# An expert's second gate/up matrix loaded as one transfer instead of two halves

### What does this kernel compute?

```python
def hier_moe(h, w_rg, b_rg, w_re, b_re, w_gate, w_up, w_down):
    ...
    # w_gate, w_up: 32 experts x 2048 x 512; w_down: 32 experts x 512 x 2048, float32
    y = jnp.zeros((N, D), jnp.float32)
    for e in range(N_EXPERTS):
        a = jax.nn.silu(hf @ w_gate[e]) * (hf @ w_up[e])
        y = y + gates[:, e:e + 1] * (a @ w_down[e]).astype(jnp.float32)
    return y.astype(h.dtype).reshape(B, T, D)
```

### What was edited?

The second matrix of experts 4 to 29 is loaded by one transfer of 4096 KB, issued when the previous expert's gate and up product is complete. Its arrival is now counted on the semaphore of its ring slot, and TensorE waits for both matrices ahead of the first of the 64 matmuls, where before it waited for the second half of the second matrix ahead of the 33rd. The last two experts' quarters are as before, but for the wait of their second quarter, which went to the count of its own quarter.

```diff
@@ -52,9 +52,8 @@
 
 GU_WORDS = KT * 2 * FE
 SLOT = KT * FE
-LEAD_SLOT = (0, 3, 2, 1)
 GATE_SLOT, UP_SLOT, DOWN_SLOT = (0, 0, 2, 1), (1, 3, 3, 2), (2, 1, 0, 3)
-LEAD_FILL, DOWN_FILL, ROUND_FILLS = (1, 1, 2, 2), (1, 1, 2, 2), (2, 2, 2, 2)
+GATE_FILL, UP_FILL, DOWN_FILL = (1, 2, 2, 3), (1, 1, 2, 3), (1, 2, 3, 3)
 EARLY_FILLS = (2, 2, 4, 2)
 HEAD, TAIL = 4, 4
 ROUNDS = (NE - HEAD - TAIL) // 4
@@ -508,11 +507,11 @@
             def weights(e, m):
 
                 first, second = (up_part, gate_part) if m == 1 else (gate_part, up_part)
+                slots = (UP_SLOT[m], GATE_SLOT[m]) if m == 1 else (GATE_SLOT[m], UP_SLOT[m])
                 sp.wait_ge(wd_used, 4 * e - 4)
-                first(e, m, 0, KT, ring_in[LEAD_SLOT[m]])
-                for h in range(2):
-                    sp.wait_ge(gu_used, 4 * e - 2 + 2 * h)
-                    second(e, m, 8 * h, 8 * h + 8, up_in[h])
+                first(e, m, 0, KT, ring_in[slots[0]])
+                sp.wait_ge(gu_used, 4 * e)
+                second(e, m, 0, KT, ring_in[slots[1]])
                 down_whole(e, m, ring_in[DOWN_SLOT[m]])
 
             with sp.Fori(0, ROUNDS) as j:
@@ -526,7 +525,7 @@
                     sp.wait_ge(wd_used, 4 * (e - 2) + c + 1)
                     gate_part(e, m, 4 * c, 4 * c + 4, gate_in[e % 2][c])
                 for c in range(4):
-                    sp.wait_ge(gu_used, 4 * (e - 1) + (3 if c == 1 else c + 1))
+                    sp.wait_ge(gu_used, 4 * (e - 1) + c + 1)
                     up_part(e, m, 4 * c, 4 * c + 4, up_in[c])
                 if e == NE - 2:
                     down_whole(e, m, ring_in[DOWN_SLOT[m]])
@@ -852,7 +851,7 @@
                         pe.wait_ge(first_in, 32)
                         pe.wait_ge(ring_in[3], 32)
                 else:
-                    pe.wait_ge(up_in[c], 16 * (e - 1 if e < HEAD or c < 2 else e - NE + 5))
+                    pe.wait_ge(up_in[c], 16 * (e - 1 if e < HEAD else e - NE + 5))
                 pe.wait_ge(gate_in[e % 2][c], 16 * (e // 2 + (e % 2) if e < HEAD else e - NE + 4))
 
             def early_down(e, q):
@@ -862,15 +861,12 @@
                     else:
                         pe.wait_ge(down_in[e % 2], 64 * (e // 2 + e % 2))
 
-            def ring_gate_up(n, m, rounds, c):
-                if c == 0:
-                    r = LEAD_SLOT[m]
-                    pe.wait_ge(ring_in[r], 16 * (ROUND_FILLS[r] * rounds + LEAD_FILL[m] + EARLY_FILLS[r]))
-                pe.wait_ge(up_in[c // 2], 16 * (n - 1))
+            def ring_gate_up(m, rounds):
+                pe.wait_ge(ring_in[GATE_SLOT[m]], 16 * (3 * rounds + GATE_FILL[m] + EARLY_FILLS[GATE_SLOT[m]]))
+                pe.wait_ge(ring_in[UP_SLOT[m]], 16 * (3 * rounds + UP_FILL[m] + EARLY_FILLS[UP_SLOT[m]]))
 
             def ring_down(m, rounds):
-                r = DOWN_SLOT[m]
-                pe.wait_ge(ring_in[r], 16 * (ROUND_FILLS[r] * rounds + DOWN_FILL[m] + EARLY_FILLS[r]))
+                pe.wait_ge(ring_in[DOWN_SLOT[m]], 16 * (3 * rounds + DOWN_FILL[m] + EARLY_FILLS[DOWN_SLOT[m]]))
 
             def pair(i, m0, rounds=None, first=False, ahead=True, last=False, over=None):
 
@@ -890,8 +886,8 @@
                                 pe.wait_ge(first_in, 48 * (2 * over + s + 1) + 32)
                         elif last or rounds is None:
                             early_gate_up(n, c)
-                        elif c % 2 == 0:
-                            ring_gate_up(n, m, rounds, c)
+                        elif c == 0:
+                            ring_gate_up(m, rounds)
                         rows_by_gate_up(s, m, 4 * c, 4 * c + 4, first and s == 1).then_inc(gu_used, 1)
                     if first and s == 1:
                         pe.wait_ge(dst_ready, 2)
```

### What did one profiled run look like?

How to read it: one execution, slowest core, us unless ns; L and a number is a source line. 1 busy time by engine, 2 the same in 40 slices (tenths; PEclk the granted TensorE clock), 3 DMA queues, 4 the chain that set the end, 5 groups by cost and what they waited for, 6 DMA issues and landing times.

```text
span 1323.9 us, 15403 instructions
## 1 busy us (share of the span) xinstructions
PE 1240.6 (94%) x6286; PEld 686.6 (52%) x6286; DVE 350.8 (26%) x715; ACT 119.9 (9%) x242; POOL 134.1 (10%) x183
## 2 busy tenths in 40 slices
PE   9999999999999999988999999999999989989974
PEld 7777777777755445434443444434444544434421
DVE  5699974001342111120101011020101111010206
ACT  3100014000310000000000000000000000000022
POOL 6111394000000100000000000000000000000000
PEclk9999999999999999999999999999999999999998
DMA  9344424664579999999999999999999999999997
GB/s 289 136 151 149 142 96 147 248 254 159 210 281 416 409 429 426 427 430 430 427 430 431 430 430 425 429 429 428 430 429 433 428 430 427 428 428 427 424 422 264
DMA packets 77807, 465.26 MB, mean 351 GB/s; under 512 B 7263, under 2 KB 49375, under 8 KB 52243
## 3 DMA queue, kind: packets, MB, share of 16 engines
q1 hardware_dynamic: 71808, 455.36, 83.9%
q0 software_dynamic: 5392, 7.87, 2.0%
q10 hardware_dynamic: 571, 1.53, 0.3%
HBM read 457.20 MB, written 20.80 MB: 361 GB/s over the span
## 4 chain that ended last, share of the span: by engine, by line
PE 55%; DMA 42%; DVE 1%; ACT 0%; issue 0%; DVEq 0%; POOL 0%; SPq 0%; POOLq 0%
DMA arena<-in_w_up_dram 30%; PE bank L839 21%; PE bank L648 21%; DMA arena<-in_w_gate_dram 10%; PE bank L831 4%; PE bank L915 4%; DMA arena<-expert_rows 1%; PE bank L612 1%; PE bank L727 1%; DMA arena<-in_w_out_dram 1%; PE bank L596 1%; PE bank L745 0%; DVE arena L1464 0%; DVE arena L1476 0%; PE bank L581 0%
## 5 line engine op out<-in xcount | busy, mean ns | idle before, releaser
L839 PE MATMUL bank<-arena,xT 128*64 128x512 f32 x2040 | 456.5, 606 | 44.7 <-DMA arena<-in_w_up_dram 35.8
L839 PEld LDWEIGHTS bank<-arena,xT 128*64 128x64 f32 x2040 | 149.7, 140 | 348.9 <-issue 287.8
L648 PE MATMUL bank<-arena 128*128 128x288 f32 x1152 | 283.9, 408 | 0.0
L648 PEld LDWEIGHTS bank<-arena 128*128 128x128 f32 x1152 | 219.1, 191 | 63.5 <-issue 3.2
L915 PE MATMUL bank<-arena,aT 128*64 128x512 f32 x1024 | 228.7, 599 | 17.8 <-ACT aT L1129 15.2
L831 PEld LDWEIGHTS bank<-x1w,x1r 128*128 128x128 f32 x1536 | 173.9, 192 | 26.3 <-issue 25.2
L831 PE MATMUL bank<-x1w,x1r 128*128 128x128 f32 x1536 | 180.0, 277 | 0.9 <-ACT x1r L1094 0.9
L915 PEld LDWEIGHTS bank<-arena,aT 128*64 128x64 f32 x1024 | 72.5, 137 | 153.5 <-issue 138.7
L1495 DVE TENSOR_TENSOR a_sb<-sl_sb,bank 128x256 f32<-128x256 f32 x32 | 19.5, 608 | 476.0 <-ACT sl_sb L1127 476.0
L1658 POOL DMA_INDIRECT expert_rows<-ysb,cur_d x31 | 30.2, 973 | 836.7 <-DVE ysb L1515 809.9
L1240 DVE SCALAR_TENSOR_TENSOR arena<-arena,wdw 128x256 f32<-128x256 f32 x240 | 104.4, 514 | 0.1
(11 more groups left out here) (283 smaller groups left out, 446.5 us busy)
## 6 DMA issues: line engine op xcount, KB each, us to landing
arena<-in_w_down_dram SPq DMA_DIRECT2D x27, 4096.0 KB, 29.9
arena<-in_w_up_dram SPq DMA_DIRECT2D x41, 2048.0 KB, 20.7
arena<-in_w_gate_dram SPq DMA_DIRECT2D x19, 4096.0 KB, 26.7
arena<-in_w_gate_dram SPq DMA_DIRECT2D x16, 2048.0 KB, 20.5
arena<-in_w_up_dram SPq DMA_DIRECT2D x7, 4096.0 KB, 26.9
arena<-in_w_in_dram SPq DMA_DIRECT2D x11, 2048.0 KB, 8.1
arena<-in_w_gate_dram SPq DMA_DIRECT2D x19, 1024.0 KB, 9.7
arena<-in_w_out_dram SPq DMA_DIRECT2D x8, 2048.0 KB, 8.6
```

The costliest lines, as they stand in the source:

```text
L648: last = pe.matmul(ps[bank][:, 0:NTOK], wsl[a][:, k, cc * P:(cc + 1) * P], rhs[:, k, :], start=(n == 0), stop=(n == KT - 1))
L839: mm = pe.matmul(ps[4 + s][BLK * h:BLK * (h + 1), :], xgT[:, k, BLK * s:BLK * (s + 1)], w[:, :, 256 * h:256 * (h + 1)], start=(k == 0), st ...
```

### How long did it take before?

| what | value |
|---|---|
| median of 3 runs | 1323.94 us (1323.87 to 1324.67) |
| the profiled execution | 1325.73 us, span 1323.9 us |
| mean granted TensorE clock | 0.985 of full speed |
| TensorE matmul busy | 1240.6 us, 94% of the span |
| DMA, mean over the span | 351 GB/s, 465.26 MB |
| chain of work that ended last | PE 55%, DMA 42% |
| TensorE idle before L839 (gate and up) | 44.7 us in all, 35.8 us of it for loads of w_up |

### What happened to the run time?

About level: a run takes 0.17% more time than it did.

| what | before | after |
|---|---|---|
| median | 1325.43 us (1323.49 to 1327.9, 20 runs) | 1327.24 us (1325.6 to 1332.1, 20 runs) |
| ratio to the kernel before | 1 | 1.0017 (95%: 1.001 to 1.0023) |
| the profiled execution, its span | 1325.73 us, 1323.9 us | 1327.55 us, 1325.4 us |

The change costs 0.17%, about 2.3 us (1.3 to 3.0 us). The ratio is estimated from all runs and is not the quotient of the two medians. Each column has twenty runs; the three told of before, with a median of 1323.94 us, are among those of the first column.

A forecast was written before the change was run, and what follows sets the result against it. The prediction took the kernel as bound by weight transfers from about 390 us to the end of the expert loads. It summed 1323.9 + 2.5 (gap) - 1.8 (fewer packets) = 1324.6 us, range 1320.5 to 1329.0.

The forecast's parts named there:

- Bound by the transfers, so a later start of TensorE costs nothing: From about 390 us to the last expert loads: gate and up start about 4.9 us later per expert, at no cost.
- A gap at the loop's first expert that is not made up later, 2.5 us: At expert 4, its second matrix issued whole only near 471 us: the loading queue runs empty, costing 2.5 us.
- Fewer packets give back 1.8 us: Over the 26 changed experts: fewer, larger packets save 0.07 us per expert, 1.8 us in all.
- No gap in steady state, with 4.2 us to spare: At later experts: the next second matrix is issued 4.2 us before the queue would be empty, so no gap.
- A transfer's start takes longer than that margin, 1350 us: Strongest counter-case, all 26 experts: a transfer's start exceeds the 4.2 us margin, 1 us of gap each, 1350 us in total.

### Why was the prediction nearly right, and which term was not?

The main cause of the measured 0.17% is one hole, a stretch of about 3 us without a transfer in the loading queue, at the first expert of the loop (expert 4). Each expert loads a first, a second and a down matrix in turn. Expert 4's second matrix may now be issued only when expert 3's whole gate and up product is done, at 470.06 us, and the queue had begun no packet of a weight load since about 468 us. Three runs show it. With the changed kernel's expert 4 alone put back to halves, the ratio to the kernel before was 1.0002 (0.9993 to 1.0011). With expert 4's first half alone held back in the kernel before, it was 1.0022 (1.0013 to 1.0031). With its whole second matrix held back to 482.12 us, it was 1.0119 (1.0104 to 1.0134).

- "Bound by the transfers, so a later start of TensorE costs nothing." Right. Between 540 and 1260 us the queue moved 305.35 MB after the change and 305.19 MB before, though gate and up of each expert start only when the whole second matrix is in. That the last fetch of expert rows is issued at 1290.61 us in place of 1283.28 us is not the cause either: with only expert 4 back in halves it was still issued 4 us late, and the time was that of before.
- "A gap at the loop's first expert that is not made up later, 2.5 us." Right in place and mechanism, a little short in size: 455 to 540 us moved 409 GB/s in place of 424, which is 3.0 us of transfer. (The 2.5 us were an estimate below the 3.6 us from which it started, not a sum.) The price is close to one to one: the kernel before with the first half held back lost 3.0 us of transfer there and was 0.22% (2.9 us) slower, with the whole matrix held back 16.5 us and 1.19% (15.8 us).
- "Fewer packets give back 1.8 us." This is the step that failed. It was worked out from a stretch with quarter transfers that moved 420 GB/s against 429 later, as if the packets made the difference. With 3309 packets fewer between 540 and 1260 us the queue moved the same bytes to within 0.2%. Expert 7's down matrix landed 2.3 us later than in the kernel before, expert 26's also 2.3 us, where a saving of 0.07 us per expert would have brought it to 1.0 us; in between it stayed within 1.8 to 2.5 us, in one trace of each kernel. The term was zero as far as these traces tell, and the sum should have been 1323.9 + 3.0, which is a ratio of 1.0023. That is the upper end of the measured 1.001 to 1.0023.
- "No gap in steady state, with 4.2 us to spare." Right, and nearly to the number. At the expert from which it was estimated, the first matrix went out at 838.11 us and landed near 859.9 us; the second was issued at 855.85 us, 4.1 us before that. At experts 5 to 29 this margin was 4.0 to 6.4 us, and at expert 4 it was missing: the second matrix was issued 0.8 us after the first had landed.
- "A transfer's start takes longer than that margin, 1350 us." It did not come: on the empty queue the first packet began at 471.02 us, 0.96 us after the issue.

The stated range, 1320.5 to 1329.0 us, holds the time with the packets' term or without it, so that it held says nothing for that term.

Why expert 4 alone? In steady state the first matrix of an expert stands in line, as the queue is behind and TensorE waits for it; before the change it landed 26.9 us after its issue. At expert 4 it is still TensorE that is behind: in the kernel before, its chain ran through without a wait for loads until 545 us. The queue had all but caught up, the first matrix landed 13.4 us after its issue, near 470.3 us, and TensorE's product ended at the same moment. The issue was tied to an engine that at this place, and only there, is the later of the two.

The transfer on the empty queue, issued at 470.06 us, took 13.82 us, 4.0 us more than its 9.8 us of bytes at 428 GB/s. Not all of this is a fixed cost: by its landing the queue had moved 5.08 MB, 0.88 MB of them of the down matrix that was issued 0.44 us behind it, which is 2.1 us. I estimate that about 1.9 us are left, 0.96 us of them ahead of the first packet. The Trainium skill, DMA: Bandwidth & Descriptors, section Anatomy of one DMA, gives a fixed cost of about 2.0 us beside the bytes for transfers that GpSimd issues, and ties most of it to the confirmation after the last byte. The trace agrees in the size, by this estimate and for a transfer that SyncE issued; it does not show the confirmation as the greater part.

### What carries over to other kernels?

A coarser transfer cost nothing here while the queue had others in line, but it is issued later; look for the place where the queue is shortest, here the start of a loop, and not at the steady state alone. Where transfers set the end, as here, a hole in them costs close to its full length even if TensorE is busy at that moment. Merging transfers is only worth it where a trace shows a price per transfer or packet; a rate from another stage of the kernel is no such proof.

### What was not expected of the hardware?

Packet count did not matter at these sizes: 17815 or 14506 packets for 305 MB gave the same throughput to within 0.2%, at 99.3% and 99.1% of the queue's time. And the queue passed on a hole almost whole over 850 us of further work, 15.8 us of 16.5 us.
